# Hybrid decoder layer: opening loads cast by one queue, first feed-forward block's loads and rows paced, one bank held longer

## The diff under test

The four opening chunks of `w_ada` are loaded by GpSimd's queue straight into four bfloat16 tiles, and the float tiles and the casts on ScalarE and VectorE are gone. The first three row tiles, their squares and their scaling come ahead in each engine's program, the angle work is split in two, the first transposes go into four banks ahead of the last chunk's product, and later row loads wait for the second column group of `W1`. The row squares of the second block come at steps 5, 8, 11, 13 of the first instead of 0, 3, 8, 13. A retention output's bank is kept from fill for six items instead of three. In the first feed-forward block ten late pieces go with a step instead of eight, five weight loads are issued at steps 0, 2, 4, 6, 7 instead of all at the end of attention, `out_done` is the step after the last `op`, and the next block's row norms move from the down steps into gate and up steps 17, 18, 20, 21, with the transposes in the down steps 2 to 5.

```diff
+F_AT = {0: ("g", 4), 2: ("u", 4), 4: ("d", 1), 6: ("g", 5), 7: ("u", 5)}
 SQ = [0, 3, 8, 13]
+SQ0 = [5, 8, 11, 13]
+def squares_at(sb):
+    return SQ if sb else SQ0
...
-        self.x6_load = {k6 + 4: [0, 1], k6 + 9: [2], k6 + 12: [3]}
-        self.x6 = {k6 + 7: 0, k6 + 10: 1, k6 + 13: 2, k6 + 16: 3}
+        self.x6_load = {k6 + 4: [0, 1], k6 + 12: [2], k6 + 14: [3]}
+        self.x6 = {k6 + 11: 0, k6 + 13: 1, k6 + 19: 2, k6 + 21: 3}
...
-        self.out_done = max(st[2] for st in self.steps if st[0] == "f" and st[1] == 0 and st[3])
+        self.out_done = max(st[2] for st in self.steps if st[0] == "f" and st[1] == 0 and any(p[0] == "op" for p in st[3])) + 1
...
-    for c2 in range(4):
-        P.sit(("t", 0, c2), X, "x")
+    for c2, b in enumerate((4, 5, 6, 3)):
+        P.sit(("t", 0, c2), (b,), "first")
...
-            if hf == 0 and j > 0:
-                lst.append(("fin", si, j - 1))
+            if hf == 1 and j > 0:
+                lst.insert(len(lst) - 2, ("fin", si, j - 1))
...
             if si == 0:
-                n = 8
-                now, late = late[:n], late[n:]
+                now, late = late[:10], late[10:]
+                if jj in (17, 18, 20, 21):
+                    now = now + [("x2", 1, (17, 18, 20, 21).index(jj))]
...
-                if si == 0:
-                    if hf == 0:
-                        now = [("x2", 1, j)]
-                    elif j == 3:
-                        now = [("h2", 1, c2) for c2 in range(4)]
+                if si == 0 and 2 <= 2 * j + hf < 6:
+                    now = [("h2", 1, 2 * j + hf - 2)]
...
             if p[0] == "o":
-                held[P.seat[p][0]] = k + 3
+                held[P.seat[p][0]] = k + 6
...
-    m.waf = [sb("waf0", VZ, 4096), sb("waf1", VZ + 16384, 4096), sb("waf2", R3, 4096)]
-    m.wab = [sb("wab0", R5, 4096, BF16), sb("wab1", R6, 4096, BF16)]
+    m.wab = [sb("wab0", R5, 4096, BF16), sb("wab1", R6, 4096, BF16), sb("wab2", R3, 4096, BF16), sb("wab3", R3 + 8192, 4096, BF16)]
...
+    pe.wait_ge(S.act_did, "scb")
     for ch in range(4):
-        pe.wait_ge(S.dve_did, "wab", ch)
-        pe.wait_ge(S.act_did, "wab", ch)
-        w = m.wab[ch % 2]
+        if ch == 3:
+            for c2 in range(4):
+                piece(("t", 0, c2))
+        pe.wait_ge(S.l_mod[ch], 0)
+        w = m.wab[ch]
...
-    for gi, (c0, n) in enumerate(GROUPS):
-        g.wait_ge(S.l_waf[2], 2)
-        if gi >= 2:
-            g.wait_ge(S.l_waf[0], 3)
-        g.e.dma_start(out=m.W1v[:, :, c0:c0 + n], ...).then_inc(*S.l_w1[gi].land(0))
-        if gi == 1:
-            for j in range(3):
-                x_stat(0, j)
-    x_stat(0, 3)
+    for ch in range(4):
+        g.e.dma_start(out=m.wab[ch].rearrange(...), in_=dr["w_ada"][:, ch * 512:(ch + 1) * 512]...).then_inc(
+            *S.l_mod[ch].land(0))
...
+    w1_load(0)
+    for j in range(3):
+        x_stat(0, j)
+    w1_load(1)
+    w1_load(2)
+    x_stat(0, 3)
+    w1_load(3)
+    w1_load(4)
     ada_load(0)
...
-    g.wait_ge(S.weighed, 63)
-    for w in (("g", 4), ("u", 4), ("d", 1), ("g", 5), ("u", 5)):
-        load_w(w)
     for p in P.pool_rest:
         piece(p)
+    g.wait_ge(S.weighed, 63)
     for st in P.steps:
         si = st[1]
         now = st[-1]
+        if st[0] == "f" and si == 0 and st[2] in F_AT:
+            load_w(F_AT[st[2]])
...
-    wada(2)
-    q.wait_ge(S.dve_did, "wab", 0)
-    q.wait_ge(S.act_did, "wab", 0)
-    wada(3)
...
-    q.wait_ge(S.dve_did, "k2t")
     load(m.wvf.rearrange("p (c n) -> p c n", c=2), dr["wkv"]...).then_inc(*S.l_wvf.land(0))
-    for n in range(3, 7):
+    q.wait_ge(S.l_w1[1], 0)
+    for n in range(4, 7):
         x_load(n)
```

More of the change, by code:

```diff
@@ L347, in woven @@
     lst = []
-    while o and o[0][0] == "op" and o[0][4] > 0:
+    while o[:1] and any(p[0] == "op" and p[4] > 0 for p in o[:2 if o[0][0] == "fin" else 1]):
         lst, o = lst + o[:1], o[1:]
@@ L352, in woven @@
         n = 1
-        while o[:1] and o[0][0] == "op" and n < len(o) and o[n - 1][4] < 3:
+        while o[:1] and o[0][0] == "op" and n < len(o) and (o[n - 1][0] == "fin" or o[n - 1][4] < 3):
             n += 1
@@ L659, in __init__ @@
         self.l_G2b = sig("l_G2b")
-        self.l_waf = sigs("l_waf", 3)
+        self.l_mod = sigs("l_mod", 4)
         self.l_x = sigs("l_x", 3)
@@ L883, in pe_program @@
         x.then_inc(*S.made.tick("mod", ch))
-    for c2 in range(4):
-        piece(("t", 0, c2))
     for sb, i, j, g, pieces in P.slots:
@@ L1134, in normal @@
         x.then_inc(*S.act_took.tick("o", sb, j))
[L1136 to L1142, removed]
     a.wait_ge(S.l_cT, 0)
     run(m.scb, m.cT, AF.Silu).then_inc(*S.act_did.tick("scb"))
-    cast(0)
-    cast(1)
+    for j in range(3):
+        squares(0, j)
     a.wait_ge(S.dve_did, "k1t")
@@ L1156, in act_program @@
     run(m.Ct, m.kk2, AF.Sin).then_inc(*S.act_did.tick("sint"))
-    for j in range(3):
-        squares(0, j)
-    cast(2)
+    squares(0, 3)
     a.wait_ge(S.dve_did, "k2f")
@@ L1163, in act_program @@
     run(m.fN, m.kk1[:, 0:512], AF.Sin, scale=-1.0).then_inc(*S.act_did.tick("sinf"))
-    cast(3)
-    squares(0, 3)
     for c2 in (1, 3):
@@ L1180, in act_program @@
                 piece(p)
-        if sb < 7 and i in SQ:
-            squares(sb + 1, SQ.index(i))
+        if sb < 7 and i in squares_at(sb):
+            squares(sb + 1, squares_at(sb).index(i))
     z_second(*late.pop())
@@ L1278, in sm, with sine_angles @@
         return m.smallc[:, SM[nm] + i:SM[nm] + i + n]
-    def angles(nm, n, ang):
-        k1, k2, red = m.kk1[:, 0:n], m.kk2[:, 0:n], m.red[:, 0:n]
+    def sine_angles(nm, n, ang):
+        k1, red = m.kk1[:, 0:n], m.red[:, 0:n]
         own(ts(k1, ang, 1.0 / (2 * PI), ALU.mult, MAGIC, ALU.add), nm, 1)
@@ L1286, in angles, with cosine_angles @@
         ts(k1, k1, -3.14159, ALU.max, 3.14159, ALU.min).then_inc(*S.dve_did.tick("k1" + nm))
+    def cosine_angles(nm, n, ang):
+        k2, red = m.kk2[:, 0:n], m.red[:, 0:n]
         own(ts(k2, ang, 1.0 / (2 * PI), ALU.mult, 0.25, ALU.add), nm, 5)
@@ L1292, in angles @@
         ts(k2, k2, -3.14159, ALU.max).then_inc(*S.dve_did.tick("k2" + nm))
[L1294 to L1300, removed]
     def scale_tokens(sb, j):
@@ L1579, in dve_program @@
     v.e.memset(m.Sf, 0.0).then_inc(*S.dve_did.tick("consts"))
[L1580 to L1583, removed]
     v.wait_ge(S.l_posk, 0)
@@ L1587, in dve_program @@
     own(tt(m.ang.rearrange("p (t f) -> p t f", t=32), bcast(m.posf, [[1, 32], [0, 48]]), bcast(sm("invt", 0), [[0, 32], [1, 48]]), ALU.mult), "ang", 0)
-    cast(0)
-    angles("t", 1536, m.ang)
-    cast(1)
+    sine_angles("t", 1536, m.ang)
+    v.wait_ge(S.l_ident, 0)
+    cp(m.identb, m.identf).then_inc(*S.dve_did.tick("identb"))
+    for j in range(3):
+        scale_tokens(0, j)
+    cosine_angles("t", 1536, m.ang)
+    v.wait_ge(S.l_tri, 0)
+    cp(m.trib, m.trif)
     v.wait_ge(S.l_posr, 0)
@@ L1595, in dve_program @@
     v.wait_ge(S.act_did, "sint")
[L1596 to L1600, removed]
+    sine_angles("f", 512, m.ang[:, 0:512])
+    cosine_angles("f", 512, m.ang[:, 0:512])
     scale_tokens(0, 3)
@@ L1622, in dve_program @@
                 own_norm(4 * p[1] + p[2])
-        if sb < 7 and i - 1 in SQ:
-            scale_tokens(sb + 1, SQ.index(i - 1))
+        if sb < 7 and i - 1 in squares_at(sb):
+            scale_tokens(sb + 1, squares_at(sb).index(i - 1))
     z_second(*late.pop())
@@ L1745, in ada_load @@
             g.wait_ge(S.made, "ada", i - 1)
-        else:
-            g.wait_ge(S.act_did, "wab", 3)
-            g.wait_ge(S.dve_did, "wab", 3)
         ch = ADA[i]
@@ L1828, in x2_stat, with w1_load @@
         tt(st[:, 1:2], st[:, 1:2], m.mhalf[:, 0:1], ALU.pow).then_inc(*S.pool_did.tick("xst2", si, j))
+    def w1_load(gi):
+        c0, n = GROUPS[gi]
+        g.e.dma_start(out=m.W1v[:, :, c0:c0 + n], in_=dr["w1"][:, c0:c0 + n].rearrange("(c p) n -> p c n", p=128)).then_inc(*S.l_w1[gi].land(0))
+    for ch in range(4):
+        g.e.dma_start(out=m.wab[ch].rearrange("p (c n) -> p c n", c=8), in_=dr["w_ada"][:, ch * 512:(ch + 1) * 512].rearrange("(c p) n -> p c n", p=128)).then_inc(
+            *S.l_mod[ch].land(0))
     g.e.memset(m.Sbf, 0.0).then_inc(*S.pool_did.tick("Sbf", -1))
@@ L1835, in pool_program @@
     g.wait_ge(S.dve_did, "consts")
-    for gi, (c0, n) in enumerate(GROUPS):
-        g.wait_ge(S.l_waf[2], 2)
-        if gi >= 2:
-            g.wait_ge(S.l_waf[0], 3)
-        g.e.dma_start(out=m.W1v[:, :, c0:c0 + n], in_=dr["w1"][:, c0:c0 + n].rearrange("(c p) n -> p c n", p=128)).then_inc(*S.l_w1[gi].land(0))
-        if gi == 1:
-            for j in range(3):
-                x_stat(0, j)
+    w1_load(0)
+    for j in range(3):
+        x_stat(0, j)
+    w1_load(1)
+    w1_load(2)
     x_stat(0, 3)
+    w1_load(3)
+    w1_load(4)
     ada_load(0)
@@ L1879, in pool_program @@
                 piece(p)
-        if sb < 7 and i in SQ:
-            x_stat(sb + 1, SQ.index(i))
```

(21 more changed lines are left out.)

## The program it belongs to

```python
mod = (silu(c) @ w_ada + b_ada)[:, None, :]            # (B,1,6D), D = 1024
sh1, sc1, g1, sh2, sc2, g2 = split(mod, 6, axis=-1)
h = rmsnorm(x, pre_norm_mix) * (1.0 + sc1) + sh1
z = h @ w_in                                            # 384+256+32+256+256+512+512 columns
cq, ckv, kpe, rq, rk, rv, rg = split(z, offsets, axis=-1)
y_mla = rmsnorm(mla_group(cq, ckv, kpe, ...), mla_out_norm)   # 8 heads, causal softmax attention
y_ret = retention_group(rq, rk, rv, rg, pos, ret_gn_gain)     # 4 heads, chunks of 128, group norm
mix = concatenate([y_mla, y_ret], axis=-1) @ w_out
x = x + g1 * rmsnorm(mix, post_norm_mix)
h = rmsnorm(x, pre_norm_ffn) * (1.0 + sc2) + sh2
f = (silu(h @ w_gate) * (h @ w_up)) @ w_down            # D_FF = 2816
x = x + g2 * rmsnorm(f, post_norm_ffn)
```

## Baseline

| | us |
|---|---|
| time, median of 3 runs (2030.83 to 2034.22) | 2031.48 |
| the profiled execution's own time | 2027.16 |
| its span, slowest core | 2025.6 |
| TensorE busy | 1861.6 (92%) |
| ScalarE busy | 941.5 (46%) |
| VectorE busy | 826.1 (41%) |
| GpSimd busy | 617.6 (30%) |
| TensorE in the chain that ended last | 78% |
| start of the first product with `W1` | 61.09 |
| `wadab<-w_ada`, 1024 KB written, median to landing, x8 | 16.3 |
| a gate and an up step of a feed-forward block, 8 matmuls each: 1.89 and 1.89, next step after | 3.45 |

### Profiler output for the unedited kernel

One profiled execution on the slowest core, in us unless ns is written; L12 is line 12 of the kernel. 1 busy time (PEld: TensorE's weight loads), 2 busy tenths in 40 slices (PEclk: granted clock), 3 DMA queues, 4 the chain that ended last, 5 costly groups with the idle time before them and its releaser, 6 DMA issues.

```text
span 2025.6 us, 37775 instructions; the slowest of 8 cores (2019.2 to 2025.6 us)
## 1 busy us (share of the span) xinstructions
PE 1861.6 (92%) x13536; PEld 968.8 (48%) x13536; DVE 826.1 (41%) x1729; ACT 941.5 (46%) x1433; POOL 617.6 (30%) x944
## 2 busy tenths in 40 slices
PE   0899999978999999999789789999999999999998
PEld 0455555545555555555434344444444444444443
DVE  6466666776233445555546223122221312222111
ACT  3456555467999999888722112121221212121111
POOL 2355555622312334454634230110202021120202
PEclk9999999998999999999999899999999999999999
DMA  9876652240311623434493631120202112020201
GB/s 259 157 193 158 136 135 93 77 95 33 112 54 48 133 77 100 117 109 118 112 223 125 148 125 42 42 83 1 103 23 84 42 53 73 22 94 11 83 1 63
DMA packets 90542, 190.42 MB, mean 94 GB/s; under 512 B 7928, under 2 KB 38264, under 8 KB 90360
## 3 DMA queue, kind: packets, MB, share of 16 engines
q1 hardware_dynamic: 61448, 157.80, 24.0%
q0 software_dynamic: 28912, 30.21, 10.5%
HBM read 164.98 MB, written 51.12 MB: 107 GB/s over the span
## 4 chain that ended last, share of the span: by engine, by line
PE 78%; DMA 6%; ACT 5%; issue 4%; DVE 3%; POOL 3%; SPq 1%; POOLq 0%; DVEq 0%; ACTq 0%
PE bank L710 41%; PE bank L995 15%; PE bank L927 10%; PE bank L956 4%; ACT PT L1008 4%; PE bank L854 4%; PE bank L716 3%; DMA Wd<-wd 1%; DMA waf<-w_ada 1%; DMA wadab<-w_ada 1%; DMA x_scr<-xt 1%; DMA xt<-x 1%; SPq L1993 1%; DMA yg<-yg_scr 0%; POOL gs L1685 0%
## 5 line engine op out<-in xcount | busy, mean ns | idle before, releaser
L1008 ACT ACTIVATE PT<-bank 128x1024 bf16<-128x1024 f32 x528 | 510.3, 1022 | 46.5 <-PE bank L927 33.6
L927 PE MATMUL bank<-Q,KT 96*128 96x512 bf16 (+3 forms) x1152 | 318.7, 365 | 30.5 <-ACT PT L1008 22.0
L710 PE MATMUL bank<-h2T,Wg 128*128 128x512 bf16 x1408 | 336.4, 383 | 1.4 <-DVE h2T L1264 1.4
L710 PE MATMUL bank<-h2T,Wu 128*128 128x512 bf16 x1408 | 333.2, 380 | 0.0
L1008 ACT ACTIVATE sgt<-bank 128x512 bf16<-128x512 f32 x176 | 105.1, 597 | 468.8 <-PE bank L710 465.9
L995 PE MATMUL bank<-Wd,h1T 128*128 128x512 bf16 x1408 | 309.2, 382 | 12.9 <-DMA Wd<-wd 12.9
L1259 DVE TENSOR_TENSOR h1T<-bank,sgt 128x512 bf16<-128x512 f32 x176 | 121.6, 691 | 408.9 <-PE bank L710 405.8
L710 PE MATMUL bank<-W,hT 128*128 128x512 bf16 (+2 forms) x1280 | 261.6, 354 | 2.6 <-ACT hT L1008 1.8
L956 PEld LDWEIGHTS bank<-V,PT 128*128 128x128 bf16 x4224 | 198.9, 98 | 125.2 <-issue 17.2
L995 PEld LDWEIGHTS bank<-Wd,h1T 128*128 128x128 bf16 x1408 | 138.2, 98 | 182.6 <-issue 18.8
L956 PE MATMUL bank<-V,PT 128*128 128x65 bf16 x4224 | 217.4, 194 | 7.9 <-DVE ym L1259 3.8
(11 more groups left out here) (175 smaller groups left out, 1855.4 us busy)
## 6 DMA issues: line engine op xcount, KB each, us to landing
xt<-x SPq DMA_DIRECT2D x64, 512.0 KB, 4.9
xf<-x_scr SPq DMA_DIRECT2D x60, 512.0 KB, 3.2
x_scr<-xt SPq DMA_DIRECT2D x32, 512.0 KB, 2.9
out<-xf SPq DMA_DIRECT2D x32, 512.0 KB, 2.6
waf<-w_ada SPq DMA_DIRECT2D x4, 2048.0 KB, 20.7
wadab<-w_ada POOLq DMA_DIRECT2D x8, 1024.0 KB, 16.3
yg_scr<-yn SPq DMA_DIRECT2D x32, 256.0 KB, 2.3
yg<-yg_scr SPq DMA_DIRECT2D x32, 256.0 KB, 4.0
```

What stands on the lines that cost most here:

```text
L710: x = pe.e.matmul(out, lhsT=l, rhs=r, start=i == 0, stop=i == len(lst) - 1)
L927: x = pe.e.matmul(ps[2 * (k % 2) + b][:, o:o + 512 - c0], lhsT=m.KT[t][0:96, h * 512 + (kb % 4) * 128:h * 512 + (kb % 4 + 1) * 128], rhs=m ...
L1008: return a.e.activation(out=out, in_=in_, func=func, **kw)
```

## Forecast, written ahead of the run

TensorE, busy for 92% of the span, was taken as the bound, so only its idle places could win: 6 + 14 + 6 = 26 us, less about 3 for collisions, 2031.5 - 23 = 2008 us, range 1996 to 2021.

## Measured

New time over old: 0.9975, so close to no change.

The changed kernel takes 2026.14 us, median of 20 runs, against 2031.66 us for the kernel before beside it: a ratio of 0.9975, interval 0.9967 to 0.9983, 5 us faster where 23 had been forecast. Each stage is counted between the first matmuls that open it; both columns are worked out from the two traces.

What follows compares the result with a forecast made beforehand.

Steps and rivals of the forecast that it cites:

- the longer hold of a retention output's bank: Start of attention: holding the bank six items instead of three frees 6 us of TensorE's 9.7 us of waits.
- a single spare bank meanwhile should be enough: Start of attention: one bank left for fill suffices during the hold, since fill pieces come about one per item.
- The opening: Kernel start: first projection product 10 to 12 us earlier; first block's projection, tied to the last weight piece, ends 6 us earlier.
- The first feed-forward block: TensorE's waits for late down weights and the next block's rows shrink by 10 and 4 us, 14 together.
- late down weights that start sooner: First feed-forward block: ten pieces per step end output pieces about three steps sooner; weight loads start 10 us sooner, gaining 10.
- the row transposes: First feed-forward block: transposes of the next block's rows get work beside them, gaining 4 us of a 4.2 us wait.
- The 3 us set aside for collisions: Whole kernel: about 3 us taken off the 26 us of gains for collisions of the denser pieces.
- The strongest way to the other side: Opening: casting queue moves pieces singly, 16.3 us per 1 MB; 8.5 MB end near 139 us, time about 2063; slower 0.05.

## Looking back

### Why the prediction was wrong

The direction was right and the size was not: 23 us forecast, 5 measured (2031.66 to 2026.14 us, ratio 0.9975). All three of its gains came out too small. What the three terms measured is told by stages of the profiled executions, as means of the cores.

- **The main cause: the longer hold of a retention output's bank, forecast to free 6 us, costs 5.** The step that failed was "a single spare bank meanwhile should be enough". The 9.7 us of waits for the normed output did vanish, but waits of 8.5 and 3.4 us for key evictions came in their place. Both kinds of eviction stand in VectorE's program, one behind the other. With two banks a fill product waits for the output's norm once; with one bank each product waits for the eviction of the one ahead, which itself stands behind the norm. With the hold put back to three items and all else kept, the first attention block took 122.3 us instead of 127.2 (121.5 before the change). The longer idle times also cost clock: from 470 to 500 us core 0 was granted 0.77 instead of 0.89, and the cores' time at 1.2 GHz in that block went from 11.8 to 20.0 us. By this stage the term alone is 11 of the 18 missing us. In the whole time the hold put back gave 1.7 us (2024.44 against 2026.14; 0.9956 against 0.9975 of the kernel before), not clear of noise.
- **The opening: the first product 10 us earlier, as forecast; 6 us to keep, forecast, and at most 2.4 kept.** The prediction itself said that the bytes do not shrink, and then still let the last piece of the projection weights come 6 us sooner. That piece landed at 85.5 us, and it had been 85.6. So the first block stretched from 38.3 to 45.8 us. On the slowest core it held 11.1 us of waits for the weights, and the granted clock was 0.68 from 40 to 60 us. With the opening's change alone the kernel took 2031.23 us, ratio 0.9997. With three of the four opening chunks left out (6 MB less) it took 2016.44 us, though the first product came only 2.6 us sooner. The Trainium skill (TensorE: Matmul & The Clock Gate, "HAM oscillation — how this bites in real kernels") describes matmul bursts between waits for DMA that start at the lower clock; the 0.68 agrees.
- **The first feed-forward block: a gain, but not from where most of it was forecast.** Its parts were 10 us for late down weights that start sooner and 4 for the row transposes. The step that failed was that the loads start 10 us sooner and so land sooner. Counted from the block's start they started 4 us sooner, as the output pieces ended only 5 us sooner (107.9 against 113.2 us), and they landed 2 us later (154.6 against 152.5 us). For the loads took 34.8 us instead of 28.6, beside the next rows, also moved forward, that share the DMA engines; with 1 MB of those rows held back they took 32.9 us. That landing sets the block's length: in all eight kernels measured the second feed-forward block started a fixed time behind it, 36.9 to 37.6 us with the new places of the row work and 43.4 to 43.5 us with the old. So the block won 6.4 us behind the landing and lost 2.1 ahead of it, together 4.3 us where 14 had been forecast. The waits for the next block's transposed rows, 5.4 us before, went as forecast and are most of what was won. This part alone gave 2026.6 us, ratio 0.9972.
- **The 3 us set aside for collisions** stood for what turned out to be 5 us of longer gate and up steps (133.8 to 138.8 us): with ten pieces a step TensorE waits 10.8 us for transposed rows and their sources, 8.6 before and 3.9 with eight a step. They cost little by themselves, since TensorE would have waited for the late weights instead: with eight a step the time was 2025.4 us, not told apart from 2026.14.
- **The strongest way to the other side**, the casting queue moving 1 MB per 16.3 us, did not come about: all 8.5 MB had landed by 87.7 us on the slowest core, not by 139.

### What to carry to other kernels

Before a bank is kept free for longer, look at who empties it: if the same engine empties the banks that are left, in the order of its program, one wait can be exchanged for several, as 9.7 us of waits were here for 11.9. An earlier start is worth what the last byte's landing allows; add up the bytes ahead of that landing, and expect a start that then has to stop and wait to cost clock as well. A load moved forward can take its DMA time from the load that is already the late one, as the rows did here. And look for the event behind which a stage ends by a fixed time: steps ahead of it can grow or shrink with little effect, as long as the event stays where it is.

### What the runs showed of the hardware that was not expected

The mean over eight cores of one stage separates effects that the total time cannot: the first attention block took 127.0 to 127.3 us in all four kernels with the long hold and 121.5 to 123.9 in the four without, while the two kernels that differ in the hold alone have totals with overlapping intervals. And a stage can change without an edit: with the opening alone changed, the first feed-forward block's gate and up steps took 136.3 instead of 133.8 us, with 9.7 instead of 8.0 us at the lower clock. What ties the two together was not tried.
